# First layer: the modulation loaded by halves of the features, the first weight unit between them

**Profile.** The page is one execution under the profiler, slowest core; times in us unless marked ns, Lnnn a source line. Parts: engine busy times, 40 slices in busy tenths (PEclk is TensorE's granted clock), DMA queues, the critical chain, the costliest instruction groups (busy, mean ns, idle before and its releaser), DMA issues.

```text
span 1753.5 us, 32485 instructions
## 1 busy us (share of the span) xinstructions
PE 1691.1 (96%) x14079; PEld 1438.7 (82%) x14079; DVE 1062.1 (61%) x1479; ACT 796.1 (45%) x1105; POOL 253.0 (14%) x220
## 2 busy tenths in 40 slices
PE   5999999999999999999999999999999999999997
PEld 3889788889988999887999688889978665567885
DVE  1877567558645343424967656657738644346887
ACT  2446742236344232225355733236446534335775
POOL 2620032132000000001620042230003000000001
PEclk9999999999999999999999999999999999999999
DMA  9562162214753434337551162216748999999994
GB/s 363 196 231 105 49 230 73 98 50 169 264 180 97 138 102 144 122 119 279 177 203 55 49 230 81 91 50 221 263 148 292 385 355 347 375 325 394 382 379 198
DMA packets 175401, 351.07 MB, mean 200 GB/s; under 512 B 5241, under 2 KB 60561, under 8 KB 174752
## 3 DMA queue, kind: packets, MB, share of 16 engines
q1 hardware_dynamic: 171024, 334.50, 53.3%
q0 software_dynamic: 4240, 14.56, 2.3%
HBM read 320.46 MB, written 28.58 MB: 199 GB/s over the span
## 4 chain that ended last, share of the span: by engine, by line
PE 78%; DMA 10%; DVE 4%; ACT 4%; issue 3%; SPq 1%; POOL 1%; DVEq 0%; POOLq 0%; ACTq 0%
PE bank L1267 6%; PE bank L1269 5%; PE bank L1268 5%; PE bank L1747 4%; PE bank L1749 4%; PE bank L1896 4%; PE bank L1748 3%; PE bank L1307 3%; PE bank L1309 3%; PE bank L1308 3%; PE bank L1865 3%; PE bank L1868 3%; PE bank L1866 3%; DMA ring<-in_moe_w_up 3%; PE bank L1180 2%
## 5 line engine op out<-in xcount | busy, mean ns | idle before, releaser
L2060 ACT ACTIVATE ring_split<-ring 128x1024 fp32r<-128x1024 f32 (+2 forms) x85 | 119.3, 1430 | 172.3 <-DMA ring<-in_ffn_w_up 100.4
L1269 PE MATMUL bank<-hT_hi,ring_split 128*128 128x384 f32 x576 | 194.4, 337 | 0.0
L3081 DVE TENSOR_TENSOR ring_split<-ring,ring_split 128x2048 fp32r<-128x2048 f32 (+1 forms) x27 | 71.7, 2685 | 140.8 <-ACT ring_split L2060 140.8
L1267 PE MATMUL bank<-hT_hi,ring_split 128*128 128x384 f32 x384 | 141.2, 368 | 0.0
L1309 PE MATMUL bank<-ring_split,hT_hi 128*128 128x256 f32 x480 | 135.2, 282 | 0.0
L1268 PE MATMUL bank<-hT_lo,ring_split 128*128 128x384 f32 x384 | 128.7, 335 | 0.0
L853 DVE TENSOR_TENSOR ring_split<-ring,w_upper_a 128x2048 fp32r<-128x2048 f32 (+2 forms) x54 | 96.5, 1814 | 51.9 <-PE bank L1896 32.1
L1747 PE MATMUL bank<-hT_hi,ring_split 128*128 128x384 f32 x352 | 120.0, 341 | 1.5 <-DVE hT_lo L3066 1.5
L1749 PE MATMUL bank<-hT_hi,ring_split 128*128 128x384 f32 x352 | 119.2, 339 | 0.0
L1748 PE MATMUL bank<-hT_lo,ring_split 128*128 128x384 f32 x352 | 117.8, 335 | 0.0
L1307 PE MATMUL bank<-w_gran,hT_hi 128*128 128x256 f32 x384 | 107.7, 280 | 1.3 <-ACT ktok L2060 1.3
(11 more groups left out here) (476 smaller groups left out, 4339.9 us busy)
## 6 DMA issues: line engine op xcount, KB each, us to landing
ring<-in_w_in SPq DMA_DIRECT2D x28, 2048.0 KB, 9.1
ring<-in_ada_w SPq DMA_DIRECT2D x24, 2048.0 KB, 11.4
ring<-in_moe_w_down SPq DMA_DIRECT2D x18, 1536.0 KB, 9.5
ring<-in_moe_w_gate SPq DMA_DIRECT2D x26, 1024.0 KB, 8.0
ring<-in_moe_w_up SPq DMA_DIRECT2D x26, 1024.0 KB, 10.9
ring<-in_w_branch SPq DMA_DIRECT2D x8, 1536.0 KB, 9.1
ring<-in_ffn_w_gate SPq DMA_DIRECT2D x11, 1024.0 KB, 5.4
ring<-in_ffn_w_up SPq DMA_DIRECT2D x11, 1024.0 KB, 7.9
```

The costliest lines, as they stand in the source:

```text
L1267: mm(out, hi, hT_hi[:, k], start=k == 0, stop=False)
L1269: last = mm(out, lo, hT_hi[:, k], start=False, stop=k == KT - 1)
L2060: return go(out, in_, ACT.Copy)
```

**Old kernel.**

- time, median of 3 runs: 1753.89 us (1753.82 to 1761.91)
- the profiled execution's own time: 1755.32 us
- its span: 1753.5 us
- PE busy: 1691.1 us (96%)
- DVE, ACT, POOL busy: 1062.1, 796.1, 253.0 us

**Task.**

```python
mod_ctx = (jax.nn.silu(c_ctx) @ ada_w[l] + ada_b[l])[None, None, :]
mod_lat = (jax.nn.silu(c) @ ada_w[l] + ada_b[l])[:, None, :]
# in trunk_layer, x of 128 context and 256 latent tokens, 1024 features:
shift1, scale1, gate1, shift2, scale2, gate2 = jnp.split(mod, N_MOD, axis=-1)
h = rmsnorm(x, p['norms'][0]) * (1.0 + scale1) + shift1
z = h @ p['w_in']
# three mixers on z, merge, output projection, then a second modulated sub-layer (SwiGLU or experts)
```

**Modification.** The four modulation units of layer 0 become two sets of two: shift and scale of features 0 to 511 first, of features 512 to 1023 second. The first unit of `w_in` moves to the third place of the ring. With the first set, TensorE runs steps 0 to 3 of blocks 0 to 3, each into a bank of its own; then it multiplies the second set, and runs steps 4 to 7 of the four blocks. GpSimd's small loads now wait for the last modulation unit, which stands fifth in the ring.

```diff
@@ -109,7 +109,8 @@
 
 
 
-ADA_FIRST = (0, 1, 2, 3)
+ADA_FIRST = (0, 1), (2, 3)
+ADA_COLS = 0, 2, 1, 3
 ADA_AT = (dict(p=(4, 5, 6), at=(7,), oc=(8, 9), wo=(10, 11), nb=(12, 13), n4=(14, 15)),
           dict(p=(16, 17), at=(18,), oc=(19, 20), wo=(21,), nb=(22, 23), n4=()))
 P_AT = (4, 7, 10)
...
@@ -117,9 +118,9 @@
 ADA_M, ADA_G = 32, 4
 
 
-ADA_SETS = [ADA_FIRST] + [at[spot] for at in ADA_AT for spot in ("p", "at", "oc", "wo", "nb", "n4") if at[spot]]
+ADA_SETS = [*ADA_FIRST] + [at[spot] for at in ADA_AT for spot in ("p", "at", "oc", "wo", "nb", "n4") if at[spot]]
 ADA_SET = {n: i for i, units in enumerate(ADA_SETS) for n in units}
-ADA_W = 2 * max(len(units) for units in ADA_SETS)
+ADA_W = 8
 BA_W = 16
 
 
...
@@ -599,7 +600,7 @@
 
 
         FF_GU, FF_DN = 11, 6
-        order = [("ada", n) for n in ADA_FIRST]
+        order = [("ada", n) for units in ADA_FIRST for n in units]
         for layer, at in enumerate(ADA_AT):
             for ada, first, last in (("", 0, 2), (0, 2, 3), (1, 3, 4), (2, 4, 7), ("at", 7, 14), ("", 14, 16), ("oc", 16, 17),
                                       ("wo0", 17, 19), ("wo1", 19, 20), ("nb", 0, 0)):
...
@@ -610,6 +611,7 @@
 
                 order += [(kind, i) for i in range(FF_GU + FF_DN) for kind in ("ff", "ff_hi")][:-1]
             order += [("ada", n) for n in at["n4"]]
+        order[2:5] = [order[4], order[2], order[3]]
         U_MOE = len(order)
         issue = list(range(U_MOE))
         u = order.index(("ff", 0))
...
@@ -664,9 +666,9 @@
             q = 4 * i + m
             return 0 if q == 0 else q - 1 if q < 4 else q if q < 16 else q - 15 if q < 28 else q - 36 if i == 13 else q - 15
 
-        def feature_bank(n):
-
-            return B[1 if n == T_G else n % 2]
+        def feature_bank(layer, n):
+
+            return B[(0, 1, 6, 7)[n] if layer == 0 and n < 4 else 1 if n == T_G else n % 2]
 
         def token_bank(n):
 
...
@@ -908,6 +910,7 @@
                     freed(sp, u)
                 if kind == "ada":
                     layer, i = divmod(at[0], ADA_U)
+                    i = ADA_COLS[i] if at[0] < len(ADA_COLS) else i
                     load(u, wslot(u, KT, 512), ada_w[layer, :, 512 * i:512 * (i + 1)].rearrange("(k p) n -> p k n", p=P))
                 elif kind == "w":
                     layer, i = at
...
@@ -1057,7 +1060,7 @@
 
                 wait(pool, "xk", layer, 0)
                 if layer == 0:
-                    first = at_ring("w", 0, 0)
+                    first = at_ring("ada", ADA_FIRST[1][-1])
                     pool.wait_ge(s_slot[slot(first)], full(first))
                 for dst, src in ((v3(baw, KT), w_in[layer, :, C_BA:C_BA + 16].rearrange("(k p) n -> p k n", p=P)),
                                  (ggain, gmlp_norm[layer].partition_broadcast(P)),
...
@@ -1263,18 +1266,26 @@
 
             def feature_step(layer, n, i, m, k):
 
-                out, hi, lo = feature_bank(n)[:, 0:TOK], upper_block(layer, i, m)[:, k], wblock(layer, i, m, True)[:, k]
+                out, hi, lo = feature_bank(layer, n)[:, 0:TOK], upper_block(layer, i, m)[:, k], wblock(layer, i, m, True)[:, k]
                 mm(out, hi, hT_hi[:, k], start=k == 0, stop=False)
                 mm(out, hi, hT_lo[:, k], start=False, stop=False)
                 last = mm(out, lo, hT_hi[:, k], start=False, stop=k == KT - 1)
                 if k == KT - 1:
                     last.then_inc(S["proj_mm"], 1)
 
+            def first_tiles(ks):
+
+                for n in range(4):
+                    if ks.start == 0:
+                        wait(pe, "p_lo" if n else "v_lo", 0, lo_n(0, n) + 1)
+                    for k in ks:
+                        if n == 0:
+                            wait(pe, "h_v", 0, k + 1)
+                        feature_step(0, n, 0, n, k)
+
             def feature_tile(layer, n):
 
                 bank_free(layer, n)
-                if layer == 0 and n == 1:
-                    keep_warm(1, 6)
                 wait(pe, "p_lo" if n else "v_lo", layer, lo_n(n // 4, n % 4) + 1)
                 for k in range(KT):
                     if n == 0:
...
@@ -1325,16 +1336,21 @@
                 if layer == 0:
                     pe.wait_ge(sc_ok, 1)
                     turn_x(layer, 0, ks=range(4))
-                    ada_quads(ADA_FIRST, 0, (0, 0, 4, 12))
-                    keep_warm(7, 2)
-                    ada_turn(ADA_FIRST, 0, KK_)
-                    keep_warm(7, 5)
-                    turn_x(layer, 0, ks=range(4, KT))
-                    pe.wait_ge(ada_cp, set_end(ADA_FIRST))
+                    ada_quads(ADA_FIRST[0], 0, (0, 4))
+                    ada_turn(ADA_FIRST[0], 0, KK_)
+                    keep_warm(7, 6)
+                    turn_x(layer, 0, ks=range(4, KT - 1))
+                    pe.wait_ge(ada_cp, set_end(ADA_FIRST[0]))
+                    first_tiles(range(4))
+                    ada_quads(ADA_FIRST[1], T_BANK[3])
+                    ada_turn(ADA_FIRST[1], T_BANK[3], KK_)
+                    pe.wait_ge(ada_cp, set_end(ADA_FIRST[1]))
+                    turn_x(layer, 0, ks=range(KT - 1, KT))
+                    first_tiles(range(4, KT))
                 else:
                     turn_x(layer, 0)
 
-                for n in range(12):
+                for n in range(0 if layer else 4, 12):
                     feature_tile(layer, n)
                     for q, u in enumerate(at["p"]):
                         if n == P_AT[q]:
...
@@ -1344,7 +1360,7 @@
                             ada_turn(at["p"], 2, KK_)
 
                 bank_free(layer, T_BA)
-                out = feature_bank(T_BA)[0:2 * BA_W, 0:TOK]
+                out = feature_bank(layer, T_BA)[0:2 * BA_W, 0:TOK]
                 for k in range(KT):
                     mm(out, ba_parts[:, k], hT_hi[:, k], start=k == 0, stop=False)
                     last = mm(out, ba_parts[:, k], hT_lo[:, k], start=False, stop=k == KT - 1)
...
@@ -2094,12 +2110,11 @@
                     wait(act, "gr_mm", layer, 4 * idx + q + 1)
                     copy(gain_rows[idx][:, q // 2, 512 * (q % 2):512 * (q % 2 + 1)], B[bank[q]][:, :]).then_inc(S["gr_ev"], 1)
 
-            def h_upper(layer, idx, split=True, between=None):
-
-                act.wait_ge(mod_ok, 4 * layer + 2 * idx + 1)
-                for k in range(0, KT, 2):
-                    if k == 2 and between:
-                        between()
+            def h_upper(layer, idx, split=True, ks=range(0, KT, 2)):
+
+                for k in ks:
+                    if k == 4 or ks.stop == KT and k == 0:
+                        act.wait_ge(mod_ok, 4 * layer + 2 * idx + 1)
                     wait(act, "xt_p", layer, KT * idx + k + 1)
                     for s, lo, hi in SEG:
                         last = go(hT[:, k, lo:hi], B[T_BANK[k % 4]][:, lo:hi], ACT.Identity, bias=mod[:, layer, 3 * idx, k, s:s + 1],
...
@@ -2169,35 +2184,39 @@
 
                 def evac(n, out, func=ACT.Copy, width=512):
                     wait(act, "proj_mm", layer, n + 1)
-                    src = B[token_bank(n)] if T_A <= n < T_G or n >= T_Z else feature_bank(n)
+                    src = B[token_bank(n)] if T_A <= n < T_G or n >= T_Z else feature_bank(layer, n)
                     go(out, src[:, 0:width], func).then_inc(S["proj_ev"], 1)
 
                 if layer == 0:
                     act.wait_ge(x_in, 32)
                     for t in range(NT):
                         x_root(layer, 0, t)
-                    ada_copy(ADA_FIRST, 0, KK_)
-                if layer == 0:
-                    h_upper(layer, 0, between=lambda: upper_w(0, 0, 0))
+                    ada_copy(ADA_FIRST[0], 0, KK_)
+                    act.wait_ge(mod_half, 1)
+                    h_upper(layer, 0, ks=range(0, 4, 2))
                     act.wait_ge(bf_ok, 1)
+                    for m in range(4):
+                        upper_w(layer, 0, m)
+                    ada_copy(ADA_FIRST[1], T_BANK[3], KK_)
+                    h_upper(layer, 0, ks=range(4, KT, 2))
                 else:
                     upper_w(layer, 0, 0)
                     h_upper(layer, 0)
                     act.wait_ge(ada_cp, set_end(ADA_AT[0]["n4"]))
-                for m in range(1, 4):
-                    upper_w(layer, 0, m)
+                    for m in range(1, 4):
+                        upper_w(layer, 0, m)
                 act.wait_ge(lw_in, 16 * (7 + 6 * layer))
                 copy(ba_hi, v3(baw, KT)).then_inc(S["w_up"], 1)
                 wait(act, "pads", layer, 1)
                 for j in range(12):
                     wait(act, "proj_mm", layer, j + 1)
-                    copy(pre[:, j, 2:2 + CTX], feature_bank(j)[:, 0:CTX])
-                    copy(pre[:, j, CTX + 6:CTX + 6 + LAT], feature_bank(j)[:, CTX:TOK]).then_inc(S["proj_ev"], 1)
+                    copy(pre[:, j, 2:2 + CTX], feature_bank(layer, j)[:, 0:CTX])
```

(40 more changed lines are left out.)

**Effect.** New time over old: 1.0124, so slower.

| | before | after |
|---|---|---|
| time, median | 1753.93 us (1753.82 to 1761.91) | 1775.65 us (1770.72 to 1782.60) |
| ratio, 95% interval | | 1.0124 (1.0093 to 1.0154) |
| the profiled execution's own time | 1755.32 us | 1770.72 us |
| its span | 1753.5 us | 1768.8 us |
| mean granted clock of the runs | 0.993 (profiled) | 0.984 to 0.988 |

The change makes the kernel slower, by 21.7 us at the median (1775.65 - 1753.93) and by 15.4 us between the two profiled executions. The profiled execution of after is its fastest one. Two runs that took 2761 us (the kernel before) and 3929 us (one experiment), in the chip's slow state, are left out of all ratios and ranges.

A forecast was written before the change was run, and what follows sets the result against it. The prediction took TensorE's waits for weights and for the vector engines preparing them as the bound. Blocks 10 us late plus 3.7 us for the ring gave 1768 us, 14 us slower, range 1761 to 1774.

The forecast's parts named there:

- That step of the prediction: Blocks 1 to 3 at the start: lower parts wait behind GpSimd's small loads until 45.58 us; first halves end at 54.9 us.
- The ring: Seventh load, freed only when the four blocks end, lands at 80.6 us; block 4 ends at 76.9 us: 3.7 us more.
- The step that failed: Sum for the whole kernel: delays at the start only, nothing taking them back later; 14 us slower.
- the late blocks: First four blocks at the start: they end at 72.7 us instead of 62.7 us, 10 us late.
- what a slow start of TensorE costs: TensorE after its idle time: a possible cost, left out of the sum without a size.
- the rest of the program: Behind the start: later ring loads are released by the same blocks, so nothing was seen that takes the delay back.
- The rival: At the start: lower parts come once weights are rounded, four blocks end near 62 us, about 1756 us; chance of same 0.14.

The follow-up runs named there:

- both edits: Against the changed kernel: GpSimd's lower parts put ahead of its ten small loads, and the first weight unit in the ring's fourth place instead of third; 1763.20 us, ratio 1.0059.

**Why the prediction was right in its mechanism and short in its size.**

**The main cause.** Of the 21.7 us, 15.9 are a late start of TensorE, and the largest part of that is GpSimd's order. The change lets TensorE run the first half of four weight blocks while the rest of the modulation loads, but three of these blocks need lower parts that GpSimd makes, and GpSimd first waits for the last modulation unit's load, until 39.1 us, and then issues ten small loads, until 45.9 us. TensorE stands still for 8.2 us ahead of block 1, and everything behind it in its order, the second modulation set too, is late. With GpSimd's lower parts put ahead of this wait and of the small loads, and nothing else changed, the modulation unit behind the fifth block was multiplied at 73.8 instead of 82.6 us, and the time fell from 1.0124 to 1.0076 of the kernel before. The share of the wait for the load and that of the small loads were not tested apart. That step of the prediction held: it put the first halves' end at 54.9 us, and the second modulation set began at 56.2 us.

**The ring.** The prediction said that the seventh load would be freed only by the end of the four blocks and cost 3.7 us more. It was issued at 74.9 us, its products began 7.7 us later, and TensorE waited 3.6 us. With the first weight unit in the fourth place of the ring that wait was gone. With both edits the products began at 69.8 us, 4.0 us ahead of the earlier lower parts alone.

**The step that failed: the sum counted a delay of the start at full clock, and nothing else.** The prediction added 10 us for the late blocks and 3.7 us for the ring, left out what a slow start of TensorE costs, and let the rest of the program run as before. Both of the terms it put at nothing were there: about 2 us in the start, with its slow products, and about 6 us of the median behind the start, without which the time would have stayed below the 1774 us where its range ended.

The first is in the trace. Predicted was a delay of 13.7 us at this modulation unit's start; the trace has 15.7, and 17.2 at its end (85.9 against 68.7 us), because the unit itself ran 3.30 instead of 1.85 us. At the end of the start 15.9 us were left (the first product behind the feature blocks at 123.2 against 107.4 us). Behind the 8.2 us wait the granted clock was 0.59, and with the late unit 0.57, that is near 1.2 of 2.4 GHz, where the kernel before has 1.00 throughout. The Trainium skill's page "TensorE: Matmul & The Clock Gate", in Part 1, says that activity releases a throttle, and lists 1.2 and 2.4 GHz as its two states; the matmuls of 0.32 and 0.17 us agree. With both waits removed and the remaining gaps filled by 19 idle products, the clock stayed at 1.00 where it had fallen as low as 0.66, and the unit came at 67.5 instead of 69.8 us. So the 15.7 us divide into 8.7 (GpSimd's wait and small loads), 4.0 (ring), 2.4 (clock in what is left) and 0.6 us, each taken after the one before. The profiled execution lost 15.4 us, all of it in the start: behind it, it took 1645.6 us against 1646.1.

**The median lost 6 us more than the start, and the cause of that is open.** The profiled execution of the changed kernel was its fastest of four; the median lost 21.7 us. All six kernels with the split lost 5.2 to 8.6 us by their medians beyond the delay of their start. With both waits removed and TensorE kept busy, the start was level with that of the kernel before (106.9 against 107.4 us), and the median was still 6.2 us higher. The kernel before, with its own filling products left out, lost 1.6 us in this way. So this part was there with the split whatever the waits of the start; which instructions lose it no run says.

The executions of the changed kernel spread from 1770.7 to 1782.6 us, and the longer ones had the lower mean clock (0.988 at 1770.7, 0.984 at 1782.6 us). That idle time makes this spread is not shown: with products in the two long waits four runs lay within 1.7 us, but with GpSimd's lower parts first and no product added four lay within 3.0 us, and with both edits and added products nine lay over 13.9 us.

**The rival didn't happen, and where it was brought about it gained nothing, as it said.** The strongest other way was that the lower parts come early, the first halves end near 45 us and the four blocks near 62 us, for 1756 us, within 0.5% of before. With all three causes of the late start taken away the second modulation set began at 46.0 us, the unit behind the fifth block at 67.5 us, and the time was 1.0034 of before. The start was as early as in the kernel before (the end of the feature blocks at 106.3 against 106.7 us), not earlier. The second modulation set still passes through products, copy, transposition, scale, shift and rounding before the second halves start at 54 us. The half-steps fill the time until 46 us, and this chain then takes back what they won.

**What stays open.** The kernel with both waits removed and TensorE kept busy was still 0.34% (0.13 to 0.54) slower than the kernel before. Its profile loses 4.8 us after the start, 2.6 of them in one stage of layer 1 whose instructions are the same (63.5 against 60.9 us). There TensorE stands idle 1.4 us longer, in a gap of 2.2 us that nothing in the profile ends (0.8 us in two gaps before), and its products take 1.2 us more at a granted clock of 0.97. The changed kernel has such a gap too, of 2.7 us. Whether the changed stream of instructions itself makes these gaps was not tested, and the same stage took 62.2 us in the kernel before without its filling products. No run says why the loss is larger on average with the split.

**What to carry to other kernels.**

Before work is moved into the time of a load, follow each of its inputs through the engine that makes it, in that engine's own order: a wait or a load's issue that stood there harmlessly ahead of late work is in the way of early work. In a ring whose places are freed by use, a unit that is put earlier passes its late release on to whatever follows it in its place. And a new wait of TensorE is priced with the slower products behind it, not by its length alone. One profiled execution shows where its own time went; whether the median went there too is read from all runs.

**What was not expected of the hardware.**

A small load cost GpSimd 0.54 to 0.92 us of its own order, and not by its bytes (0.54 us for 4 KB, 0.56 for 256 KB, 0.92 for 64 KB): ten of them and a memset held it from 39.1 to 45.9 us, nearly the time of three lower parts (7.0 us). The page "DMA: Bandwidth & Descriptors" of the Trainium skill, in "Rules for kernel authors", names the issue time of the sequencer as the only thing that spreading loads over engines saves; the trace shows such a time on GpSimd, with these numbers, but no run here moved the loads to another engine. And the same unchanged stage of layer 1 took 60.9 to 65.1 us in the profiled executions of these kernels, so differences of a few microseconds are read from the stage that was changed and not from the end of the span.
